# Two-layer hybrid decoder block: router, start of the first expert, and final norm and stores rearranged

### Which function is being tuned?

```python
def moe_swiglu(h, router, w13, w2):
    logits = (h @ router).astype(jnp.float32)
    top_val, top_idx = lax.top_k(logits, TOP_K)
    top_w = jax.nn.softmax(top_val, axis=-1)
    gate = jnp.sum(jax.nn.one_hot(top_idx, N_EXPERTS, dtype=jnp.float32) * top_w[..., None],
                   axis=-2).astype(h.dtype)
    out = jnp.zeros_like(h)
    for e in range(N_EXPERTS):
        out = out + gate[..., e:e + 1] * swiglu(h, w13[e], w2[e])
    return out
...
    return rms_norm(x, norm_final)
```

### What does the change do?

- The two later copies of the turned tokens to `xT` go to DVE and ACT, where DVE made both; the logits of the last four chunks wait for both copies.
- ACT runs one Sqrt on a constant before the squares of the router's norm; the load of the final gain is issued by ACT in the cross-attention part, where it was issued in the router.
- The two top weights are sigmoids of the scaled difference and of its negative, where one Exp on ACT and three small DVE operations made them. The operations that make the difference stand behind the count of tokens; the first `low` stands ahead of the use of the weights.
- ACT makes `high(1)` ahead of both copies of the gathered rows; DVE makes `low(1)` between the two halves. The first gate product waits for the first half of the rows only, and for the second half ahead of its third part.
- At the end DVE multiplies the second token tile by the gain in two halves, the first ahead of the last adds. The scaling and the stores go by halves of 512 columns: four stores of 256 KB, three from SyncE (SP) and one from ACT.

```diff
@@ -427,6 +427,7 @@
         mem_tp = sem("mem_tp")
         fin_sq, fin_var, fin_root, fin_warm, out_done = sem("fin_sq"), sem("fin_var"), sem("fin_root"), sem("fin_warm"), sem("out_done")
         fin_out = [sem("fin_out0"), sem("fin_out1")]
+        first_scaled = sem("first_scaled")
         dve_q, dve_p, dve_fin = sem("dve_q"), sem("dve_p"), sem("dve_fin")
 
         def group(*name):
@@ -648,9 +649,13 @@
                             else:
                                 sp.wait_ge(L["m_lo"], ps * PASS_PARTS + (2 * (n - SLOTS) + 3))
                             moe_load(n)
-            sp.wait_ge(fin_out[0], 1)
-            sp.dma_start(out[0, 0:P, :], xn[:, 0, :]).then_inc(out_done, 16)
-            sp.wait_ge(out_done, 32)
+            for c in range(2):
+                c_ = slice(c * 512, (c + 1) * 512)
+                for a in range(TT):
+                    if (a, c) != (1, 1):
+                        sp.wait_ge(fin_out[a], c + 1)
+                        sp.dma_start(out[0, a * P:(a + 1) * P, c_], xn[:, a, c_]).then_inc(out_done, 16)
+            sp.wait_ge(out_done, 64)
 
 
         @block.gpsimd
@@ -1141,9 +1146,9 @@
                     pe.wait_ge(L["xt_first"], 2)
                     logits(range(0, 4))
                     turn_added(1)
-                    for j in range(2):
-                        pe.wait_ge(L["xt_last"], j + 1)
-                        ins = logits((2 * j + 4, 2 * j + 5))
+                    pe.wait_ge(L["xt_last"], 1)
+                    pe.wait_ge(L["xt_first"], 3)
+                    ins = logits(range(4, 8))
                     ins.then_inc(L["logit_ps"], 1)
 
                     pe.wait_ge(L["count_in"], past("count_in") + 1)
@@ -1249,6 +1254,8 @@
                             if what == "up" and i > 0:
                                 pe.wait_ge(L["m_hid"], (ps * NE + e) * STEPS + (i if i < STEPS - 1 else i - 1))
                             for j in range(parts):
+                                if what == "gate" and i == 0 and j % 2 == 0:
+                                    pe.wait_ge(L["m_gather_lo"], (ps * NE + e) * 2 + (j // 2 + 1))
                                 pe.wait_ge(L["m_lo"], ps * PASS_PARTS + (e * PARTS + first + j + 2))
                                 part = [f.rearrange("p (k n) -> p k n", n=w) for f in ring(e * PARTS + first + j)]
                                 deep = KC // parts
@@ -1300,7 +1307,6 @@
                                 after_part(e, first + j)
 
                         for e in range(NE):
-                            pe.wait_ge(L["m_gather_lo"], (ps * NE + e) * 2 + 2)
                             into_hidden(e, "gate", 0, (0, 1))
                             into_hidden(e, "up", 0, (2, 3))
                             into_hidden(e, "gate", 1, (0, 1))
@@ -1561,6 +1567,11 @@
                 def norm_between(k, p):
                     if (k, p) == (22, 0):
                         sums(1, 0)
+                    if l == 1 and (k, p) == (23, 3):
+                        act.wait_ge(L["gla_in"], past("gla_in") + 1)
+                        act.wait_ge(L["h_masked"], past("h_masked") + 2 * HEADS)
+                        act.wait_ge(L["h_dexp_in"], past("h_dexp_in") + HEADS)
+                        act.dma_start(lastg[:, :], t["norm_final"].rearrange("(o d) -> o d", o=1).broadcast_to([P, D])).then_inc(last_in, 16)
                     if (k, p) == (22, 1):
                         sums(1, 1)
                     if (k, p) == (22, 2):
@@ -1626,6 +1637,8 @@
                     elif p == 1:
                         turn_hi("ffn_t", Hhi, "norm_ffn", (0, 1))
                     if p == 2:
+                        if l == 1:
+                            chain(act.activation(junk[:, 0:1], ones[:, 0:1], ACT.Sqrt))
                         sums(2, 0)
 
                 blocks((29,), None, first_half)
@@ -1642,6 +1655,9 @@
                     act.wait_ge(lo_done, past("lo_done") + PIECES * MIX_BLOCKS)
                     high(0, 0)
                     sums(2, 1)
+                    n, turned = turn_no("ffn_t", 3)
+                    act.wait_ge(L["turn_ps"], past("turn_ps") + n + 1)
+                    act.activation(xT[:, 6:8, :].rearrange("p k s -> p (k s)"), turned[:, :], ACT.Copy).then_inc(L["xt_first"], 1)
                     root(2)
                     act.wait_ge(L["inverse_done"], past("inverse_done") + 3)
                     for a in range(TT):
@@ -1691,9 +1707,8 @@
                 else:
 
                     act.wait_ge(L["top_e_in"], past("top_e_in") + 1)
-                    act.activation(tw[:, :, 0:1], tw[:, :, 0:1], ACT.Exp).then_inc(L["top_e"], 1)
+                    act.activation(tw[:, :, 2:4], tw[:, :, 0:2], ACT.Sigmoid).then_inc(L["top_e"], 1)
                     act.wait_ge(L["npass_ready"], past("npass_ready") + 1)
-                    act.dma_start(lastg[:, :], t["norm_final"].rearrange("(o d) -> o d", o=1).broadcast_to([P, D])).then_inc(last_in, 16)
                     npass = act.value_load(npass_i[0:1, 0:1], min_val=1, max_val=TT)
 
                     with act.Fori(0, npass) as ps:
@@ -1732,11 +1747,12 @@
                                 act.activation(yhl[:, 0, c * 512:(c + 1) * 512], bank[4 + c][:, :], ACT.Copy,
                                                scale=slot_gate[:, 0:1]).then_inc(L["m_y_hi"], 1)
 
+                        high(1, ps)
                         gathered(0, 0)
                         gathered(0, 1)
                         for e in range(NE):
                             for d in range(PARTS):
-                                if e + d > 0:
+                                if e > 0 or d > 1:
                                     high(e * PARTS + d, ps)
                                 if e > 0 and d == 1:
                                     outputs(e - 1)
@@ -1771,9 +1787,11 @@
             act.activation(rstd2[:, :], ssum2[:, :], ACT.Sqrt).then_inc(fin_root, 1)
             act.wait_ge(L["last_scaled"], 1)
             act.wait_ge(fin_var, 2)
-            act.activation(xn[:, 1, :], xn[:, 1, :], ACT.Copy, scale=ssum2[:, 1:2]).then_inc(fin_out[1], 1)
-            act.wait_ge(fin_out[1], 1)
-            act.dma_start(out[0, P:2 * P, :], xn[:, 1, :]).then_inc(out_done, 16)
+            for c in range(2):
+                c_ = slice(c * 512, (c + 1) * 512)
+                act.activation(xn[:, 1, c_], xn[:, 1, c_], ACT.Copy, scale=ssum2[:, 1:2]).then_inc(fin_out[1], 1)
+            act.wait_ge(fin_out[1], 2)
+            act.dma_start(out[0, P:2 * P, 512:1024], xn[:, 1, 512:1024]).then_inc(out_done, 16)
 
 
         @block.vector
@@ -2206,11 +2224,9 @@
                 if l == 1:
                     for v in (place, chosen, gates):
                         op(dve.memset(v[:, :, NE:NE + 1], 0.0))
-                    for j in range(2):
-                        n, ps = turn_no("ffn_t", 2 + j)
-                        dve.wait_ge(L["turn_ps"], past("turn_ps") + n + 1)
-                        op(dve.tensor_copy(xT[:, 2 * j + 4:2 * j + 6, :].rearrange("p k s -> p (k s)"), ps[:, :]),
-                           L["xt_last"], j + 1 - past("xt_last"))
+                    n, ps = turn_no("ffn_t", 2)
+                    dve.wait_ge(L["turn_ps"], past("turn_ps") + n + 1)
+                    op(dve.tensor_copy(xT[:, 4:6, :].rearrange("p k s -> p (k s)"), ps[:, :]), L["xt_last"], 1 - past("xt_last"))
                     norm_var(2)
                     invert(2)
 
@@ -2269,8 +2285,6 @@
                                          topf[:, :, 0:2].unsqueeze(3).broadcast_to([P, TT, 2, NE]), ALU.is_equal))
                     op(dve.tensor_tensor(chosen_b[:, :, :], oh[:, :, 0, :], oh[:, :, 1, :], ALU.add), L["count_in"], 1)
                     op(dve.tensor_tensor(chosen[:, :, 0:NE], oh[:, :, 0, :], oh[:, :, 1, :], ALU.add))
-                    op(dve.tensor_tensor(tw[:, :, 1:2], top[:, :, 1:2], top[:, :, 0:1], ALU.subtract))
-                    op(dve.tensor_tensor(tw[:, :, 0:1], tw[:, :, 1:2], inverse[:, 2, :].unsqueeze(2), ALU.mult), L["top_e_in"], 1)
                     COUNT = UP[0]
 
                     def prepare(e, part, ps):
@@ -2291,27 +2305,28 @@
                         dve.wait_ge(dve_q, n + (part + 1) * TT)
                         dve.sem_inc(L["m_gated" if part else "m_onehot"], 1)
 
+                    def low(n, ps):
+                        dve.wait_ge(L["m_hi"], ps * PASS_PARTS + (n + 1))
+                        hi, lo = ring(n)
+                        dve.tensor_tensor(lo, raw_part(n), hi.bitcast(F32), ALU.subtract).then_inc(L["m_lo"], 1)
+
                     dve.wait_ge(L["count_ps"], past("count_ps") + 1)
                     op(dve.tensor_copy(place[:, :, 0:NE], bank[COUNT][:, 0:TT * NE].rearrange("p (a e) -> p a e", a=TT)))
                     prepare(0, 0, 0)
                     op(dve.tensor_reduce(most[:, 0:1], bank[COUNT][:, TT * NE:(TT + 1) * NE], axis=AX.X, op=ALU.max))
```

(30 more changed lines are left out.)

### What does the profiler show before the change?

The page is one execution under the profiler, slowest core; times in us unless marked ns, Lnnn a source line. Parts: engine busy times, 40 slices in busy tenths (PEclk is TensorE's granted clock), DMA queues, the critical chain, the costliest instruction groups (busy, mean ns, idle before and its releaser), DMA issues.

```text
span 2000.3 us, 25060 instructions
## 1 busy us (share of the span) xinstructions
PE 1965.6 (98%) x9672; PEld 1639.8 (82%) x9672; DVE 1497.2 (75%) x1400; ACT 1281.1 (64%) x1229; POOL 37.8 (2%) x72
## 2 busy tenths in 40 slices
PE   8999999999989999999899999999999999999997
PEld 7978889888879888889778888888888888888886
DVE  5875675455455956674488998888989898898987
ACT  5557556454445566465577777777777777777776
POOL 2100000000000000000100000000000000000000
PEclk9999999999999999999999999999999999999999
DMA  7444555455555545555399999999999999999995
GB/s 236 154 165 144 189 176 166 147 175 188 171 166 158 167 149 165 173 175 172 136 392 381 357 358 367 358 375 355 365 365 357 377 355 365 368 350 379 352 370 231
DMA packets 197118, 527.61 MB, mean 264 GB/s; under 512 B 6048, under 2 KB 41080, under 8 KB 197000
## 3 DMA queue, kind: packets, MB, share of 16 engines
q1 hardware_dynamic: 194560, 519.85, 72.5%
q0 software_dynamic: 2000, 5.06, 0.8%
q10 hardware_dynamic: 440, 1.09, 0.2%
HBM read 523.88 MB, written 2.10 MB: 263 GB/s over the span
## 4 chain that ended last, share of the span: by engine, by line
PE 49%; DVE 1%; ACT 0%; issue 0%; DVEq 0%; ACTq 0%
PE psum L802 15%; PE psum L804 15%; PE psum L803 15%; PE psum L1212 1%; PE psum L1180 0%; PE psum L1194 0%; PE psum L1182 0%; DVE sb_mlo L2312 0%; PE psum L1163 0%; ACT sb_mhi L1639 0%; DVE sb_x L2366 0%; PE psum L1200 0%; DVE sb_xn L2432 0%; ACT sb_gqk L1711 0%; ACT L1711 0%
## 5 line engine op out<-in xcount | busy, mean ns | idle before, releaser
L2312 DVE TENSOR_TENSOR sb_mlo<-sb_mraw,sb_mhi 128x2048 fp32r<-128x2048 f32 x337 | 769.9, 2291 | 105.2 <-ACT sb_mhi L1639 98.7
L1639 ACT ACTIVATE sb_mhi<-sb_mraw 128x2048 fp32r<-128x2048 f32 x337 | 645.7, 1919 | 263.5 <-PE psum L804 263.5
L1825 DVE TENSOR_TENSOR sb_wlo<-sb_raw,sb_whi 128x1024 fp32r<-128x1024 f32 (+1 forms) x310 | 374.0, 1209 | 343.2 <-ACT sb_whi L1370 340.0
L1370 ACT ACTIVATE sb_whi<-sb_raw 128x1024 fp32r<-128x1024 f32 (+1 forms) x310 | 322.7, 1046 | 339.2 <-PE psum L804 305.3
L802 PE MATMUL psum<-sb_mhi,sb_Bhi 128*128 128x512 f32 x896 | 358.6, 400 | 1.8 <-DVE sb_Blo L2321 1.5
L804 PE MATMUL psum<-sb_mhi,sb_Blo 128*128 128x512 f32 x896 | 353.5, 395 | 0.0
L803 PE MATMUL psum<-sb_mlo,sb_Bhi 128*128 128x512 f32 x896 | 353.5, 394 | 0.0
L802 PE MATMUL psum<-sb_whi,sb_Hhi 128*128 128x512 f32 (+1 forms) x704 | 279.2, 397 | 4.8 <-DVE sb_wlo L1825 4.1
L804 PE MATMUL psum<-sb_whi,sb_Hlo 128*128 128x512 f32 (+1 forms) x704 | 271.7, 386 | 0.0
L803 PE MATMUL psum<-sb_wlo,sb_Hhi 128*128 128x512 f32 (+1 forms) x704 | 271.6, 386 | 0.0
L802 PEld LDWEIGHTS psum<-sb_mhi,sb_Bhi 128*128 128x128 f32 x896 | 168.7, 188 | 43.6 <-DVE sb_mlo L2312 5.2
(11 more groups left out here) (327 smaller groups left out, 2292.4 us busy)
## 6 DMA issues: line engine op xcount, KB each, us to landing
sb_mraw<-in_moe_w_dram SPq DMA_DIRECT2D x170, 2048.0 KB, 8.6
sb_raw<-in_w_in_dram SPq DMA_DIRECT2D x63, 1024.0 KB, 5.1
sb_raw<-in_ffn_w_dram SPq DMA_DIRECT2D x30, 1024.0 KB, 5.0
sb_raw<-in_x_wkv_dram SPq DMA_DIRECT2D x16, 1024.0 KB, 5.3
sb_raw<-in_gla_proj_dram SPq DMA_DIRECT2D x8, 1024.0 KB, 5.0
sb_raw<-in_m_proj_dram SPq DMA_DIRECT2D x8, 1024.0 KB, 5.1
sb_raw<-in_w_out_dram SPq DMA_DIRECT2D x8, 1024.0 KB, 5.0
sb_raw<-in_x_wq_dram SPq DMA_DIRECT2D x8, 1024.0 KB, 5.1
```

What stands on the lines that cost most here:

```text
L1370: act.activation(split_piece(whi, k, p, kind, w)[0:rows], raw_piece(k, p, kind, w)[0:rows], ACT.Copy)\
L1639: act.activation(ring(n)[0], raw_part(n), ACT.Copy).then_inc(L["m_hi"], 1)
L1825: dve.tensor_tensor(split_piece(wlo, k, p, kind, w)[0:rows], raw_piece(k, p, kind, w)[0:rows], split_piece(whi, k, p, kind, w)[0:rows].bit ...
L2312: dve.tensor_tensor(lo, raw_part(n), hi.bitcast(F32), ALU.subtract).then_inc(L["m_lo"], 1)
```

### How long did it take before?

| | |
|---|---|
| time, median of 3 runs | 2001.4 us (2001.25 to 2001.94) |
| the profiled execution | 2002.1 us, span 2000.3 us |
| busy share of the span | PE 98%, DVE 75%, ACT 64%, POOL 2% |
| mean granted TensorE clock | 0.994 of full speed |
| `high`, ACT L1639, one part | 1919 ns mean, x337 |
| `low`, DVE L2312, one part | 2291 ns mean, x337 |
| one product matmul of the experts, PE L802 to L804 | about 395 ns, overlapping: they start every 0.23 us |
| weight loads of the expert products waiting for DVE L2312, 1030 to 1980 us | 4.0 us in total, 14 times |
| last DMA issue by ACT | 1995.88 us |

### What was expected?

The experts were taken as bound by TensorE, busy 98% of the span, so savings around them count whole. Router 0.85 + end 1.0, about 1.9 us: 2001.4 - 1.9 = 1999.5 us, range 1997.7 to 2001.1.

### What happened to the run time?

Run time stayed within half a per cent, down by 0.13%.

| | before | changed |
|---|---|---|
| time, median of 22 runs each | 2001.59 us (2000.28 to 2003.08) | 1999.47 us (1997.36 to 2000.64) |
| ratio | | 0.9987, 95% interval 0.9981 to 0.9993 |
| the profiled execution, span | 2002.1 us, 2000.3 us | 1999.44 us, 1997.7 us |
| busy share, PE / DVE / ACT | 98 / 75 / 64% | 98 / 75 / 64% |
| mean granted clock | 0.994 | 0.994 |

The medians lie 2.1 us apart; the ratio of 0.9987 is 0.13%, or 2.6 us, with an interval of 1.4 to 3.8 us, so the change makes the kernel faster, by about 0.1%. The 2 us have to be looked for in a span of 2000, so the traces are cut at four marks that every kernel has: the first logits matmul, the table load in front of the first Silu of the experts, the first matmul of the last scatter, and the end of the span.

A forecast was written before the change was run, and what follows sets the result against it.

The forecast's parts named there:

- the saving comes through whole: Experts: bound by TensorE, busy 98% of the span, so time saved before its first product or behind its last is kept.
- The search 0.7 us earlier: Router: with the table loaded ahead, the top-2 search waits only for the logits and begins at about 993.7, not 994.46.
- The copies on two engines give nothing: Router: splitting the copies gains nothing, since DVE's second copy was hidden under the first logits.
- The router's gain of 0.85 us: Router and first expert's start: the earlier search and the start on half the rows together gain about 0.85 us.
- the wait in front of the second weight part: First expert: part 1 starts at 1008.3 without a wait, where it started at 1009.15 after the low part.
- the start of the first product: First expert: rows are split near 1005.5, then part 0 takes twelve matmuls of 0.23 us.
- ACT's queue: Router: table load and sigmoid end near 999.4, then 1.58 us issue, 1.28 us load, 1.92 us high part.
- The end, 1.0 us forecast: End of the kernel: the halved gain product and the earlier first stores together gain about 1.0 us.
- Half of a 1.23 us product off the path: End: half of the 1.23 us gain product leaves the path, about 0.45 us.
- the first stores go out 0.46 us earlier: End: first stores start after half the scaling, forecast 0.6 us earlier; smaller rows may take some back.
- The strongest way to slower: ScalarE's longer queue delays gathered rows 2 us more, three stores on one queue end late: 2003.5 us; chance of slower 0.04.

### Why was the prediction right in its time, and where its steps missed?

The main cause of the 2.1 us (2001.59 to 1999.47) is two stretches that TensorE spends waiting, the router with the first expert's start, and the end; the experts between them are bound by TensorE and gave nothing. The end changed alone shortened its stretch from 12.56 to 11.65 us and took 0.7 us off the median; the router and start changed alone took 1.9 us off the median and left the end at 12.57. Together they measured 2.1 and, beside another run of the kernel before, 2.7 us. In the traces the router stretch is 30.11 and 31.57 us with the old code, which differ by the time that the gather ran at half clock (5.30 and 6.73 us long), and 28.40 and 28.44 with the new code, the logits at full clock in all four. Against the shorter old one the gain is 1.7 us, and 1.7 + 0.9 = 2.6; against the longer one it is 3.2. The changed kernel's first trace, with half its logits at half clock, has 30.03. Which of these is common, so few traces cannot say.

**That the saving comes through whole.** Right: the prediction held that the experts would neither add nor swallow anything. Their weight loads waited 4.0 us in total for DVE's low parts before and after, and their stretch was 967.27 to 967.95 us in all traces, in no order that follows the change.

**The search 0.7 us earlier.** It was argued that the top-2 search waits for the norm's root behind a 1.28 us table load, and would wait for the logits alone. In five of the six traces with the new copies or the load ahead it began 5.57 or 5.17 us after the first logits matmul where it had been 6.24: 0.67 less or more. The reason was only half told. With the Sqrt load back in its old place the search still began at 5.57, since ACT's share of the copies had already freed DVE; each of the two parts reaches the search by itself.

**The copies on two engines give nothing.** Right in time, and off in mechanism: it was argued that DVE's second copy was hidden. In the trace of before it did not run under the first logits but under the second (from 991.41 us), and moving it to ACT was not free. The second logits wait for both copies now and start 3.61 instead of 3.18 us in, and without the split the search began 0.40 us earlier, which was not forecast. With both copies back on DVE the router stretch was 28.62 against 28.40 us, so the 0.40 did not arrive. The kernel with both copies on DVE had the lowest median of all, 3.2 us below the kernel before, not separated from the others.

**The router's gain of 0.85 us: the term that was too small.** It measured 1.7 us against the old trace with the shorter gather and 3.2 against the trace of before. One part of it was right: the wait in front of the second weight part goes away. In the trace of before the last matmul of part 0 starts at 1008.49 us, so the first of part 1 could have started near 1008.72, and it started at 1009.15. From the first product to the first Silu's table load the kernels with the half-row start take 13.38 to 13.43 us and those without 13.93 to 13.96, 0.55 less. The other part was the start of the first product. It was forecast near 1005.5, 17.3 us after the first logits matmul, where the trace of before had it 17.61 after; it was found 15.02 after, 2.3 us earlier than forecast. The step that failed is ACT's queue. The prediction put the sigmoid's table load behind the weights' difference, on the path, so that the sigmoid would end 11.2 us after the first logits matmul; it ended 9.77 after, 1.4 earlier. Behind it the prediction put 1.58 us of issue, as in the trace of before; it was 0.70, another 0.9. The two make the 2.3. In fact the load ran right behind the row scaling, ahead of ACT's wait for the difference:

```profile
996.79 1.28 ACT L1710 ACT_TABLE_LOAD   x1
1000.03 0.21 ACT L1710 ACTIVATE sb_tw<-sb_tw 128x4 f32<-128x4 f32 x1 [1.96 <-DVE sb_tw L2320]
1000.94 1.28 ACT L1652 ACT_TABLE_LOAD   x1 [0.70 <-issue]
```

These lines are of the changed kernel with full-clock logits. ACT is idle for 1.96 us between its load and the sigmoid: the load costs nothing here. The start on half of the rows, with the order of the parts that goes with it, is the largest single piece that was undone alone: with whole rows again, the router stretch was 1.2 us longer and the time 2000.38 us, 0.9 to 1.6 above the changed kernel. It also takes the end of the gather off the path to the first product. With the old start a gather 1.43 us longer made the first product 1.43 us later; with the new start nothing before the first product waits for the second half. That a slow gather costs the new kernel less follows from this, but no trace with the new start has a gather longer than 5.86 us, so no run shows it. The Sqrt's load ahead is worth 0.65 us in the stretch and 0.6 us in the median beside it (not separated by the intervals), and not through the search but through the issue time of ACT, 1.30 us without it and 0.70 with it. The sigmoid in place of the Exp, the later place of the difference and the final gain's load taken out of the router were never undone alone; what each is worth is not shown.

**The end, 1.0 us forecast, 0.9 measured.** Half of a 1.23 us product off the path was put at 0.45 and is 0.54 us; the first stores go out 0.46 us earlier behind the reciprocal where 0.6 was said; 0.1 us of the two together came back as a longer transfer: the DMA engines' busy share adds up to 2.82 us over the four stores of 256 KB, against 2.66 over the two of 512 KB.

**The strongest way to slower** was a longer queue of ACT that delays the gathered rows, and late stores. ACT's queue does set the start of the first product now: the first gathered half was copied at 1004.05 us, 5.05 us into the gather and right behind the high part, where with whole rows it was copied 3.82 us into the gather, as soon as TensorE had it. But the first product comes 1.16 us earlier than in the old trace with the shorter gather. No run showed the delay of 2 us, and with three stores in line on one queue the end was 0.9 us shorter.

The sum, 1.9 us forecast against 2.1 measured, is in part luck. The forecast made ACT's queue 2.3 us too long. It was also worked out from the one trace of the kernel before, whose gather was 1.43 us longer than in the other old trace, so the router that it started from was 1.46 us too long by that other trace. The two errors act against each other and leave 0.85 us too little at the router; the end had 0.1 too much. The measurement, about 1 us wide on either side, cannot tell 1.9 from 2.6.

**The table load.** The Trainium skill (ScalarE: Activation LUTs, What ACT_TABLE_LOAD costs) gives 1283 ns for a load and about 1380 ns more for a drain with it. The trace agrees on the first, 1.28 us for every load, and shows no such drain around it here: in the kernel without the load ahead the load starts at 993.16, 0.01 us after the copy before it has ended, and the Sqrt follows 0.02 us behind it.

### What carries over to other kernels?

A load ahead, a split of work or a start on half the data is worth what the next wait behind it allows; two parts of this change served the same wait, so undo each part of such a change alone before its gain is booked. Where the stages between two waits are bound by a full engine, small gains at both ends add up and can be read from the stretches of the trace even when the times of 11 runs do not separate them, if it is asked first which instructions of the stretch lie on its path and whether the granted clock under those was the same. Here a gather at half clock moved the old kernel's first product by 1.43 us, so a forecast worked out from one trace started from a router 1.46 us longer than another trace of the same code shows.

### What did the runs show of the hardware that had not been expected?

- The half clock can fall on other instructions from run to run of one program. The changed kernel had its second logits (16 matmuls) in 3.55 us at a granted clock of 0.50 in one trace and in 1.92 us at 1.00 in the other, with the same 0.84 us wait ahead of them; the same gather code took 6.73 and 5.30 us. The Trainium skill (TensorE: Matmul & The Clock Gate, What's actually happening) says that the same kernel can have a different number of matmuls at the low clock from run to run, by the phase of the hardware's free-running monitor when the kernel starts; the variation agrees with these traces, which show it at the fall of the clock and in the middle of the kernel. With nothing changed in the code the router stretch differed by 1.46 us in the old kernel and by 1.63 in the changed one.
- The sigmoid's table load was not held back by the wait for its input: it ran at 996.79, while the input came near 1000.0. In the kernel before, the load in front of the router's Sqrt started at 992.56, after 2.56 us of idle time, behind the wait for DVE's sum that ended at 992.48; the other trace of the old router shows the same, 993.00 behind 992.92. With the Sqrt's load ahead left out of the changed kernel, the load of that same Sqrt started at 993.16, right behind the copy of the tokens and 0.05 us before the sum ended at 993.21, so there it was not held. What decides which of the two happens, no run here shows.
- ACT's issue time between the sigmoid (or the Exp of before) and the first table load of the experts' loop was 0.69 to 0.73 us where ACT had been idle for 1.95 us or more ahead of the activation, 1.30 where it had been idle for 0.74 and 0.79, and 1.57 and 1.58 where it had not been idle. The old router alone has an Exp and a DMA issue there. The same 1.30 stood in the kernel without the Sqrt's load ahead and in the one with it and with both copies on DVE, so it does not belong to either part as such. In those two the loop's load starts 2.25 and 2.30 us after the sigmoid's load has ended, where it starts 2.86 us or more after it in the group of 0.70. The cause was not tried and stays open.
- The stretch up to the first logits matmul, which no experiment touched, ranged from 988.22 to 990.47 us over eight traces, and the experts' stretch from 967.27 to 967.95. A single profiled execution cannot show a gain of 2 us in its total.
